# Residual rows written to DRAM, the second expert block's weights loaded in their place, and a seventh PLE tile projected during routing

### Which function is being tuned?

```python
x = x + mixed                                   # the residual, 9 tiles x 1024 columns
h = rms_norm(x, lp['g_ffn']).reshape(B * T, D)
idx, wts = hier_route(h, ...)                   # top-1 of 4 groups, top-2 of 8 experts
x = x + moe_ffn(h, idx, wts, w_e_gate, w_e_up, w_e_down)
gate = jax.nn.sigmoid(rms_norm(x, lp['g_ple']) @ lp['w_ple_gate'])
return x + gate * (p @ lp['w_ple_proj'])        # p: 256 columns per row; "projected" below
```

### Which lines change?

Tiles 0 to 7 of `R` are stored to DRAM as they are made, and chunks 0 to 3 of the second block (block 1) are loaded into their place in SBUF during the mixer's output stage. The third block's chunks then go to `raw` where the second's went. In the tail the eight tiles of `R` are read back. A seventh PLE tile is projected within routing: its transposes stand between projections 4 and 5, its products behind the first slots' transposes, where `idle_products` stood. Two PLE tiles are left for the tail.

```diff
+        ahead = [mem[:, CONST + CH * c:CONST + CH * (c + 1)] for c in range(4)]
...
-        Q0 = 3
+        Q0 = 2
...
         def project_banks(i):
-            return (1, 3) if i % 2 == 0 else (4, 5)
+            return (6, 7) if i == NQ - 1 else (1, 3) if i % 2 == 0 else (4, 5)
...
+            def keep_residual(t):
+                sp.dma_start(X1[t], R[:, t, :]).then_inc(s_xo[0], 16)
+
+            def load_ahead(c):
+
+                sp.wait_ge(s_xo[0], 16 * (5 + 2 * c + 2))
+                sp.wait_ge(s_mraw[c], 16)
+                sp.dma_start(ahead[c].rearrange("p (k n) -> p k n", k=4), expert_chunk(1, c)).then_inc(s_mraw[c], 16)
+
+            def load_third(c):
+                sp.wait_ge(s_mraw[c], 32)
+                load_expert_chunk(2, c, job(0, c) + 1)
...
                 if t == Q0:
-                    load_expert_chunk(1, 0, job(0, 0) + 1)
+                    load_third(0)
                 r = rows_of(t)
                 if t == NT - 1:
                     for c in (1, 2):
-                        load_expert_chunk(1, c, job(0, c) + 1)
+                        load_third(c)
...
             sp.dma_start(w_ple_late.rearrange("p (k n) -> p k n", k=2), a["w_ple_proj"][0].rearrange("(k p) n -> p k n", p=P)).then_inc(s_gp, 16)
+
+            for t in range(TS):
+                sp.dma_start(R[:, t, :], X1[t]).then_inc(s_xo[1], 16)
...
-            for i in range(3, NQ - 1):
-                projected(i)
+            projected(3)
+            p_turned(6)
+            projected(4)
             slots_hi(0, 1)
-            projected(NQ - 1)
+            projected(5)
+            projected(6)
             slots_hi(1, 2)
...
-            with act.Fori(0, NE, 2) as e0:
+            def two_blocks(e0, next_first=raw):
...
+            two_blocks(0, next_first=ahead)
+            with act.Fori(2, NE, 2) as e0:
+                two_blocks(e0)
...
-            late_rows(2)
...
             dve.wait_ge(s_mlv, J_PLE + 4)
+            dve.wait_ge(s_xo[1], 16 * (4 + TS))
             add_first_experts()
...
             ple_project(4)
+            p_transpose(6)
             ple_project(5)
             pe.wait_ge(s_tab, 1)
-            pe.wait_ge(s_convs, 1 + 2 * (NQ - 1))
+            pe.wait_ge(s_convs, 1 + 2 * 5)
             slots_turned(0, 16, None)
-            idle_products(7, 9)
+            ple_project(6)
             pe.wait_ge(s_xsl, 1)
             gate(0, 0, lambda c: c)
```

More of the change, by code:

```diff
@@ L246, in build_step @@
         q_late = [qb[0], qb[1], graw[:, D:2 * D]]
-        late_banks = [(0, 1), (2, 3), (4, 7)]
+        late_banks = [(0, 1), (2, 3)]
         XD = nc.dram_tensor("x_parts", (NT, P, 2, D), F32).ap()
@@ L251, in build_step @@
         TD = nc.dram_tensor("taps_by_channel", (C, TAPS), F32).ap()
+        X1 = nc.dram_tensor("residual_rows", (TS, P, D), F32).ap()
         H = nc.dram_tensor("h_rows", (TOKENS, D), F32).ap()
@@ L522, in ple_rows_in @@
         def ple_rows_in(t):
-            return 16 * (NQ // 2 + (t - Q0) // 2 + 1)
+            return 16 * (len(range(Q0 + (t - Q0) % 2, NT, 2)) + (t - Q0) // 2 + 1)
         def extra_blocks(eng, count, block_of):
@@ L756, in _ @@
                 sp.dma_start(H[t * P:(t + 1) * P], hb[t % 2]).then_inc(s_hst[t % 2], 16)
+                if t >= 2 and t % 2 == 0:
+                    load_ahead(t // 2 - 1)
+                keep_residual(t)
             for t in (NT - 2, NT - 1):
+                if t == TS:
+                    load_ahead(3)
                 sp.wait_ge(s_h, t + 1)
                 sp.dma_start(H[t * P:t * P + rows_of(t)], hb[t % 2][0:rows_of(t)]).then_inc(s_hst[t % 2], 16)
+                if t < TS:
+                    keep_residual(t)
             for t in range(Q0, NT):
@@ L774, in _ @@
             sp.dma_start(raw_view(5), expert_chunk(0, 5)).then_inc(s_mraw[5], 16)
-            load_expert_chunk(1, 3, job(0, 3) + 1)
-            with sp.Fori(1, NE - 1) as e:
+            load_third(3)
+            for c in (4, 5):
+                load_expert_chunk(1, c, 6 + c + 1)
+            with sp.Fori(2, NE - 1) as e:
                 for c in range(6):
@@ L1276, in projected, with expert_hi @@
                     nc.scalar.activation(q_out[:, h * C:(h + 1) * C], bank(b), ACT.Copy).then_inc(s_convs, 1)
-            def expert_hi(J, slot, c, arrived, used, jobs=1):
+            def expert_hi(J, slot, c, arrived, used, jobs=1, source=raw):
                 act.wait_ge(s_mraw[c], arrived)
@@ L1281, in expert_hi @@
                     act.wait_ge(s_use, used)
-                nc.scalar.activation(whl[:, 0, slot * CH:(slot + 1) * CH], raw[c], ACT.Copy).then_inc(s_mhi, jobs)
+                nc.scalar.activation(whl[:, 0, slot * CH:(slot + 1) * CH], source[c], ACT.Copy).then_inc(s_mhi, jobs)
             for t in range(NT + 2):
@@ L1361, in _ @@
                     for i in range(4):
-                        expert_hi(None, slot(i), i, 16 * e + 32, 6 * e + (3 + i))
+                        expert_hi(None, slot(i), i, 16 * e + 32, 6 * e + (3 + i), source=next_first if b == 0 else raw)
                     out_left(1 - b, 6 * e + 6, 16 * e + 16, 2 * e + 2)
@@ L1375, in _ @@
             nc.scalar.activation(pT_late[:, 0:2 * PLE], bank(2), ACT.Copy).then_inc(s_3pT, 1)
-            nc.scalar.activation(pT_late[:, 2 * PLE:3 * PLE], bank(3, PLE), ACT.Copy).then_inc(s_3pT, 1)
             def late_rows(t):
@@ L1778, in select, with expert_lo @@
                     chain(red(ek[k][:, at], rows(prod, NE), AX.X, ALU.add))
-            def expert_lo(J, slot, c, jobs=1):
+            def expert_lo(J, slot, c, jobs=1, source=raw):
                 dve.wait_ge(s_mhi, J + 1)
                 at = slice(slot * CH, (slot + 1) * CH)
-                lo_part(nc.vector, whl[:, 1, at], whl[:, 0, at], raw[c]).then_inc(s_mlv, jobs)
+                lo_part(nc.vector, whl[:, 1, at], whl[:, 0, at], source[c]).then_inc(s_mlv, jobs)
             SPLIT = 6
@@ L1906, in _, with two_blocks @@
             dve.sem_inc(s_hl, 1)
-            with dve.Fori(0, NE, 2) as e0:
+            def two_blocks(e0, next_first=raw):
                 for b in range(2):
@@ L1910, in _ @@
                     slot = lambda i: slot_of(6 * b + 6 + i)
-                    expert_lo(6 * e + 6, slot(0), 0)
+                    expert_lo(6 * e + 6, slot(0), 0, source=next_first if b == 0 else raw)
                     hidden(6 * e + 4, e + 1)
                     for i in (1, 2, 3):
-                        expert_lo(6 * e + (6 + i), slot(i), i)
+                        expert_lo(6 * e + (6 + i), slot(i), i, source=next_first if b == 0 else raw)
                     out_right(1 - b, 6 * e + 6, 16 * e + 16, 2 * e + 2)
@@ L1920, in _ @@
                     slots_lo(b, e + 3)
+            two_blocks(0, next_first=ahead)
+            with dve.Fori(2, NE, 2) as e0:
+                two_blocks(e0)
             J = job(NE, 4)
@@ L2460, in _ @@
             down(job(NE, 4), lambda c: slot_of(job(NE, 4) + c))
-            pe.wait_ge(s_3pT, NQ + 2)
+            pe.wait_ge(s_3pT, NQ + 1)
             pe.wait_ge(s_xsl, NE + 2)
@@ L2517, in _ @@
                 if t < 2:
-                    pe.wait_ge(s_convs, 1 + 2 * NQ + 2 * (t + 2))
+                    pe.wait_ge(s_convs, 1 + 2 * NQ + 2 * min(t + 2, Q0))
                 if t >= 2:
```

### What did one profiled run look like?

The page is one execution under the profiler, slowest core; times in us unless marked ns, Lnnn a source line. Parts: engine busy times, 40 slices in busy tenths (PEclk is TensorE's granted clock), DMA queues, the critical chain, the costliest instruction groups (busy, mean ns, idle before and its releaser), DMA issues.

```text
span 1249.6 us, 18051 instructions
## 1 busy us (share of the span) xinstructions
PE 1209.1 (97%) x6256; PEld 1009.4 (81%) x6256; DVE 922.5 (74%) x950; ACT 709.0 (57%) x876; POOL 408.0 (33%) x399
## 2 busy tenths in 40 slices
PE   7999998999999999899999999999999999999998
PEld 6887987788778888578888888888888888886886
DVE  4222876677793325689999999999999999987452
ACT  4322315565562113467777777787778777765221
POOL 2110017655150000234355435543454445432000
PEclk9999999999999999899999999999999999999999
DMA  6995211111263211399999999999999999985521
GB/s 232 297 272 156 67 40 63 68 37 39 96 215 114 84 59 64 110 350 387 391 381 371 385 369 364 387 372 384 387 392 390 405 395 402 379 335 203 169 99 53
DMA packets 81409, 305.01 MB, mean 244 GB/s; under 512 B 32306, under 2 KB 35074, under 8 KB 53584
## 3 DMA queue, kind: packets, MB, share of 16 engines
q1 hardware_dynamic: 71136, 286.50, 62.4%
q0 software_dynamic: 10224, 17.85, 3.8%
HBM read 281.70 MB, written 42.13 MB: 259 GB/s over the span
## 4 chain that ended last, share of the span: by engine, by line
PE 57%; DVE 1%; ACT 1%; issue 0%; DVEq 0%; ACTq 0%
PE ps L490 17%; PE ps L492 17%; PE ps L491 17%; PE ps L2009 4%; PE ps L2016 1%; PE ps L2383 1%; PE ps L2308 1%; ACT whl L1392 0%; ACT mem L1345 0%; DVE whl L458 0%; DVE mem L1954 0%; DVE mem L1953 0%; ACT mem L1347 0%; DVE ahl L455 0%; PE ps L2032 0%
## 5 line engine op out<-in xcount | busy, mean ns | idle before, releaser
L455 DVE TENSOR_TENSOR whl<-mem,whl 128x2048 fp32r<-128x2048 f32 x203 | 464.0, 2288 | 27.5 <-ACT whl L1282 20.2
L490 PE MATMUL ps<-whl,ahl 128*128 128x512 f32 x1136 | 448.1, 394 | 1.3 <-ACT mem L1141 0.8
L492 PE MATMUL ps<-whl,ahl 128*128 128x512 f32 x1136 | 436.6, 384 | 0.0
L491 PE MATMUL ps<-whl,ahl 128*128 128x512 f32 x1136 | 435.8, 384 | 0.0
L1282 ACT ACTIVATE whl<-mem 128x2048 fp32r<-128x2048 f32 x198 | 379.9, 1919 | 95.8 <-PE ps L492 95.4
L490 PEld LDWEIGHTS ps<-whl,ahl 128*128 128x128 f32 x1136 | 214.6, 189 | 43.5 <-issue 3.5
L492 PEld LDWEIGHTS ps<-whl,ahl 128*128 128x128 f32 x1136 | 213.5, 188 | 43.0
L491 PEld LDWEIGHTS ps<-whl,ahl 128*128 128x128 f32 x1136 | 214.3, 189 | 38.9
L977 POOL DMA_INDIRECT y_rows<-mem x35 | 94.6, 2704 | 290.3 <-DVE mem L1888 284.7
L1064 ACT ACTIVATE mem<-mem 128x1024 bf16<-128x1024 f32 (+1 forms) x45 | 39.7, 882 | 149.1 <-DVE mem L1793 97.4
L972 POOL DMA_INDIRECT mem<-h_rows,mem x36 | 101.1, 2809 | 43.6 <-POOL mem L1021 30.0
(11 more groups left out here) (245 smaller groups left out, 1312.8 us busy)
## 6 DMA issues: line engine op xcount, KB each, us to landing
mem<-in_w_e_gate SPq DMA_DIRECT2D x66, 1024.0 KB, 7.4
mem<-in_w_e_up SPq DMA_DIRECT2D x66, 1024.0 KB, 7.2
mem<-in_w_e_down SPq DMA_DIRECT2D x66, 1024.0 KB, 8.0
x_parts<-ahl SPq DMA_DIRECT2D x9, 1024.0 KB, 7.9
ahl<-x_parts SPq DMA_DIRECT2D x9, 1024.0 KB, 4.8
mem<-in_x_prompt SPq DMA_DIRECT2D x16, 512.0 KB, 4.2
mem<-y_rows SPq DMA_DIRECT2D x14, 512.0 KB, 5.8
mem<-in_w_in SPq DMA_DIRECT2D x4, 1024.0 KB, 11.1
```

The costliest lines, as they stand in the source:

```text
L455: return which.tensor_tensor(out, full, hi.bitcast(F32), ALU.subtract)
L490: nc.tensor.matmul(out, act_hi, whl[:, 0, w_at], start=first, stop=False)
L491: nc.tensor.matmul(out, act_hi, whl[:, 1, w_at], start=False, stop=False)
L492: return nc.tensor.matmul(out, act_lo, whl[:, 0, w_at], start=False, stop=last)
```

### What were the times without the change?

| | |
|---|---|
| median of 3 runs | 1250.52 us |
| profiled execution: its own time, its span | 1251.41 us, 1249.6 us |
| TensorE (PE), VectorE (DVE), ScalarE (ACT) busy | 97%, 74%, 57% of the span |
| expert loop, first to last hidden transpose on PE | 547.87 to 1116.73 us |
| PE's waits between 600 and 1140 us, each line | at most 1.4 us in total |
| the three late PLE tiles on PE (L2468) | 1124.46 to 1134.92 us |
| DMA share at 1100-1115, 1115-1120, 1120-1125, 1125-1130 us | 1.01 to 1.02, 0.74, 0.23, 0.03 |
| DMA rate at 1110-1115 us | 409 GB/s |

### What was predicted before the run?

The prediction took TensorE to bound the kernel through the expert loop. It summed 1250.5 + 1.5 (routing) + 3.5 (scatter in the tail) + 0.5 (clock) = 1256.0 us, between 1250.0 and 1260.5 us.

### What happened to the run time?

Change in run time: +0.58%.

The changed kernel takes 1257.02 us, median of five runs (1255.27 to 1259.47), against 1250.52 us: the ratio is 1.0058 with a 95% interval of 1.0044 to 1.0072, so it is slower, by 6.5 us in the medians. Its profiled execution took 1257.02 us with a span of 1255.3 us, 5.7 us more than the span of before.

The account below looks back on a forecast made before the run.

Parts of the forecast that it names:

- The second block's weights being early buys nothing: Expert loop: TensorE hardly waits and no chunk comes late for a product, so early weights gain nothing; no time counted.
- Routing longer by 1.5 us: Routing: the seventh tile's 3.53 us of products and 0.45 us of transposes start the gate some 1.5 us later.
- The tail gains nothing from one late tile less: Tail: TensorE saves 3.5 us of products, but the chain that ends last does not pass through them; little gain.
- The scatter late by 3.5 us: Tail: the residual read fills the DMA queues, so the scatter lands at 1127.5 to 1129 us; 3.5 us counted.
- Half clock, 0.5 us: Ahead of the gate product: TensorE idles some 8 us, which lowers the granted clock; 0.5 us counted.
- The strongest way to the other side: Tail: scatter lands in time, TensorE's saved 3.5 us release the chain, routing loses 1.5: 1248.5 us; no separate chance given.

### Why was the prediction right, and where its sizes were off?

The forecast was 1256.0 us, slower; 1257.02 us were measured, and the main cause it named is the one that the runs show. That the number came so near is partly luck: one term was far too small, and two were too large.

The main cause is the read of the eight residual tiles in the tail. It keeps the DMA engines full (403 GB/s at 1120 to 1125 us, where 89 GB/s had moved before), so that the second last scatter lands at 1128.0 us, 7.65 us after its issue; ScalarE waits 5.92 us for it ahead of its copy, and the weight split and the first addition wait behind the copy. With the read moved into the second expert block, where the changed kernel's DMA share was 0.48 and 0.27 at 550 to 560 us, the same kernel took 1253.08 us against 1256.64 on the same chip: 3.56 of the 5.2 us that it lost there to the kernel before (1251.43 us). With the read left out altogether it took 1253.22, 1.9 us above the kernel before beside it.

In the traces of these two kernels, with the read in the tail and with the read moved, the scatter makes 2.48 us of the difference and a longer stretch behind the first addition 0.79. What stays when the read is moved is 1.65 us in the medians. Its trace shows two losses there against the kernel before: 1.02 us in routing, with the seventh tile, and 1.39 us behind the first addition, with TensorE at half clock. So the half clock is the second cause. In the first trace of the changed kernel it is even the larger item, 3.90 us against 1.93 for the scatter, but most of it is there without the read too: 3.16 us in the trace with the read left out.

- "The second block's weights being early buys nothing": right against the kernel before, whose TensorE waited for none of them. It missed what they do within the change. With the seventh tile alone, chunk 3 of the second block landed late, ScalarE waited 5.8 us for it, and the loop grew by 4.1 us. The weights loaded ahead pay for the delay that the tile's row stores put on the weight loads; they take away a cost that the tile brings along, and gain nothing beyond that.
- Routing longer by 1.5 us: right in kind, too large. The products of the tile took the place of idle products and of a wait, and the tile's transposes cost about 0.2 us (from 525.43 to 525.65 us) and not 0.45, a number that the rows named for it do not show. Measured 0.83 us.
- The tail gains nothing from one late tile less: shown. The stretch from the spilled block's hidden transposes to the first addition is 18.36 us with three late tiles and 18.36 us with two, where no read disturbs the scatter. Behind the first addition a late tile less even goes with a loss: with the tile's part alone, the stretch to the end was 115.84 us against 114.51.
- The scatter late by 3.5 us: mis-sized. The forecast went by the median of all scatters, 10.4 us from issue to landing; this one took 7.65. It landed when the forecast said, at 1128.0 us within 1127.5 to 1129, but that was luck: all marks of that execution's tail stood 1.5 us later by then, so only 1.93 us of it was delay; 2.47 us in a second execution of the changed kernel. The copy's 5.92 us of waiting for the scatter took the place of 3.33 us of waiting for TensorE.
- Half clock, 0.5 us, for TensorE idling some 8 us ahead of the gate product: the term that was far too small, though the idling was shorter (0.96 and 4.98 us). In the tail 2.30 us were lost between the first addition and the end, with the granted clock at 0.50 from 1140 to 1145 us, that is at 1.2 of 2.4 GHz. In the second block another 1.60 us were lost at 0.80 to 0.86, which the forecast did not see at all. The terms summed to 5.5 us in the forecast and to 6.66 us in the traces: the clock's share was too small by 3.4 us, the scatter's and routing's too large by 2.2, and so the sum stayed near.
- The strongest way to the other side was that the scatter's packets slip between the read's and land in time, for 1248.5 us, a time that lay outside the stated range of 1250.0 to 1260.5 us. The scatter did not land in time. The Trainium skill's page "DMA: Bandwidth & Descriptors", section "Queues, rings and completion order", says that an engine takes turns between its queues packet by packet. No run here shows the order of packets; whatever it is, the scatter landed 7.65 us after its issue with the read under way, and in time for a copy 5.79 us after its issue with the read moved.

Left open is what brings the clock down in the tail. It fell in all seven profiled executions other than that of the kernel before, with each part of the change alone as with both. The gaps on TensorE ahead of the residual's transposes were 4.98, 4.27, 3.28 and, with sixteen more idle products, 1.40 us; the kernel before, with gaps of 0.84 and 0.61 us, kept 1.00. The small idle products did not keep the clock up, but 1.44 us of idling stood ahead of them. So the length of the last gap alone does not decide it, and no run shows what does. The kernel before was profiled only once: over its 19 runs on the second chip the granted clock goes from 0.993 to 0.999, so what it loses to the clock differs from run to run as well.

### What carries over to other kernels?

Freeing memory by a round trip to DRAM was paid for here where the read back stood: a transfer that no engine is seen waiting for still took time from a small one that an engine did wait for. Put it where the DMA share is low, not where the buffer is next needed; here the second block had room, and in the tail a scatter needed the queues. Taking work from an engine gained nothing here, as the chain that ended last did not go through that work; look for its line in the chain first. And a change with two parts can hide a dependence between them: each part alone cost 3.5 to 4.2 us here and both together 5.2 to 6.5, less than their sum, as the early weights of the one part take away a wait that the other alone has.

### What did the runs show of the hardware that was not expected?

- The fall to half clock in the second block comes and goes. Two executions of the changed kernel and one without the read had it (570.46, 570.49 and 570.50 us from the first block to the spilled one), one with more idle products in the tail did not (568.89), though its program is the same up to the tail. The Trainium skill's page "TensorE: Matmul & The Clock Gate", section "Part 1: The HAM clock gate", says of the slow products at a kernel's start that their number differs between runs of one kernel. Here a fall within the kernel does, with 1.6 us between the executions; no run shows whether the reason is the same.
- Where it fell in the second block, the loss was nearly the same in all three executions: 1.60 to 1.64 us. The profiles of two executions of one program can so differ by that much, which is more than the seventh tile costs in routing (0.83 us).
- Twenty idle products of 128 columns kept TensorE busy for 4.73 us, up to 1.40 us ahead of the residual's transposes and 1.44 us behind the work ahead of them. The clock fell to 0.50 behind the transposes nevertheless.
